# Start of a hybrid encoder step: warm-up matmuls, first weights in three pieces, later squares, the index-key unit moved

## The chip, the cores and the metric

The program runs on one core of a Trainium2 chip. The metric is the device time of one execution in microseconds (us), as the median over several executions.

## What is computed

The reference is one step of a two-layer encoder on 512 prompt rows and 128 sample rows (8 sequences of 16), 640 rows in all, each 1024 wide. Layer 0 mixes with sparse attention, layer 1 with a gated MLP; after each mixer come a convolutional FFN and a gated addition. The change touches only the very first stage, the projection of layer 0:

```python
def rms_norm(x, g):
    y = xf * lax.rsqrt(jnp.mean(xf * xf, axis=-1, keepdims=True) + EPS)
    return y * g
...
z = h @ w_in                                  # h = rms_norm(x, norm_mix[0])
q, k, v = z[..., :O_Q], z[..., O_Q:O_K], z[..., O_K:O_V]
qi, ki, wi = z[..., O_V:O_QI], z[..., O_QI:O_KI], z[..., O_KI:]
...
s = einsum('bqhd,bkd->bqhk', qi, ki)          # indexer: which keys each query keeps
```

## The kernel before

Five engines run programs written out by hand. They meet at semaphores alone, and each works its own list strictly in order. Every matrix product is cut into units of 256 output columns (the table UNITS). Products are made exact enough by splitting each operand into a high and a low half: ScalarE (ACT) copies a weight piece to `w_hi` (`split_hi`, L1109), VectorE (DVE) subtracts that from the raw weights to give `w_lo` (`split_lo`, L1438), and TensorE (PE) adds three products, high by high, high by low and low by high. Raw weights of a unit come through one of two buffers `w_raw`, so unit 2 can only be loaded once unit 0 has been split. x is treated the same way in eight chunks of 128 features: `operand_hi` on ACT (L1112) and `operand_lo` on DVE (L1444).

The first stage has nine units: 0, 2 are indexer queries, 1 (KI) the index keys, 3 to 8 queries, keys and values. For units 0, 2 and so on, `product_a` runs on PE in two steps: j=0 makes four tiles of 128 rows (96 matmuls of 128x256), j=1 the fifth (24 matmuls). Unit 0 takes x chunk by chunk as it arrives (L763). Unit 1 is narrow (72 columns) and has its own function, `product_ki`: 48 matmuls of 72x320 (L826), a copy to SBUF by ACT (`z_ki`, L1176), and five transposes back (L833), followed by the ten transposes of unit 0's result (`turn`, L890).

The norm is applied late: x goes into the products unnormed, and each row of a result is scaled by `rcol` when ACT drains it out of PSUM (L1188). To get `rcol`, ACT squares the chunks of x (`square_x`, L1119), DVE adds them up (`add_square`, L1469), PE sums over partitions (`col_stats`, L869, called from `extra` after j=0 of unit 0), DVE and ACT make the inverse root (L1450, L1128 with a load of ACT's function table, L1452 to L1456). Only two square buffers exist, so the square of chunk n waits for the sum of chunk n-2.

SyncE (SP) issues the loads. After the first ones it waits until all of x has been split and squared (`squared` of chunk 7, L469), since the cached index keys that come next lie in the same SBUF as x; then it issues `qeq`, four loads of index keys, and only behind them the weights of units 2, 3 and on (L450). GpSimd (POOL) makes `w_lo` of unit 1 (L1795).

`project(i)` is the list of ACT, and another function of that name the list of DVE, for unit i:

```python
    def project(i):                      # ACT, before
        if 1 <= i < V:
            split_hi(i + 1)
        if i == 0:
            root_col("mix0")
            act.wait_ge(col_inv, n_col_inv["mix0"])
...
            pe.wait_ge(free_act, n_free_act[u - 1, j])   # PE, before unit u, step j
```

Of the kernel before, what the change touches and what calls it, by code (L numbers as in the profile page):

```python
# [26 lines left out]
P = 128  # L27
D = 1024
KC = D // P
# [65 lines left out]

V_BANK = (0, 1, 4, 2, 3)
# [6 lines left out]
def bass_hybrid_step(nc, weights, xT_in, pT_in, gains_in, qkgain_in, rope_in, ident_in, onehot_in, qeq_in,  # L103
                     keyT_in, val_in, kidxT_in, pastT_in, convw_in, vgain_in, spat_in, spat_s_in, sbias_in,
                     yT_out, k_out, v_out, ki_out, gv_out, conv_out):
    with ExitStack() as ctx:
# [153 lines left out]
        s_w0, w0_hi, w0_lo = sem("s_w0"), sem("w0_hi"), sem("w0_lo")  # L260
# [13 lines left out]
        X_LOADS = [(0, 1), (1, 2), (2, 4), (4, 6), (6, 8)]  # L274
# [161 lines left out]
        def _(sp):  # L436
# [16 lines left out]
            half = KC // 2 * WU  # L453
            first = weights[OFFSET[0]:OFFSET[1]].rearrange("(p c) -> p c", p=P)
            sp.dma_start(xT[:, 0:1, :], xT_in[:, 0:1, :]).then_inc(s_x[0], 16)
            sp.dma_start(w_raw[0][:, 0:half], first[:, 0:half]).then_inc(s_w0, 16)
            sp.dma_start(xT[:, 1:2, :], xT_in[:, 1:2, :]).then_inc(s_x[1], 16)
            sp.dma_start(w_raw[0][:, half:], first[:, half:]).then_inc(w_loaded[0], 16)
            for i in range(2, len(X_LOADS)):
                n0, n1 = X_LOADS[i]  # L460
                sp.dma_start(xT[:, n0:n1, :], xT_in[:, n0:n1, :]).then_inc(s_x[i], 16)
            sp.dma_start(ident[:, :], ident_in).then_inc(s_const, 16)
# [228 lines left out]
        def _(pe):  # L691
            def free(u, j):

                if u - 1 in by_proj:
                    pe.wait_ge(proj_ready, n_proj_ready[int(UNITS[u - 1][0][3]), KC - 2 + j])
                elif u - 1 in by_act:
                    pe.wait_ge(free_act, n_free_act[u - 1, j])
                elif u - 1 in wide:
                    pe.wait_ge(free_act, n_free_act[u - 1, V_BANK.index(2 * j + 1)])
                elif u >= 1:  # L700
                    pe.wait_ge(free_dve, n_free_dve[u - 1, j])
# [40 lines left out]
            def product_a(u, hi, lo, ready=None):  # L742

                w = WIDTH[u]
                wh = w_hi(u)[:, 0:KC * w].rearrange("p (k c) -> p k c", k=KC)
                wl = w_lo(u)[:, 0:KC * w].rearrange("p (k c) -> p k c", k=KC)
                if u:
                    lower_part(pe, u)
                for j, tiles in enumerate((range(4), (4,))):
                    free(u, j)  # L750
                    if u == INDEX_AFTER + 1 and j:
                        pe.wait_ge(relu_p_ready, len(n_relu_p_ready))
                    if ready and j == 0:
                        for k in range(KC):
                            if u == 0 and k == 0:
                                pe.wait_ge(w0_lo, 1)
# [60 lines left out]
            def product_ki(u, hi, lo):  # L817
# [4 lines left out]
                free(u, 0)  # L822
                for k in range(KC):
                    for n, (w, x) in enumerate(((wh, hi), (wh, lo), (wl, hi))):
                        for i in range(2):
                            last = pe.matmul(psum[0:WKI, i, 0:T // 2], w[:, k, :], x[:, k, i * T // 2:(i + 1) * T // 2],  # L826
                                             start=(k == 0 and n == 0), stop=(k == KC - 1 and n == 2))
                last.then_inc(product, 1)
                extra(u, 0)
                free(u, 1)  # L830
                pe.wait_ge(free_act, n_free_act[u, 0])
                for t in range(TT):
                    last = pe.transpose(psum[:, 2, WKI * t:WKI * t + WKI], z_ki[0:WKI, P * t:P * t + P],  # L833
# [100 lines left out]

            for i in range(9):
# [161 lines left out]
        def _(act):  # L1097
# [33 lines left out]
            for n in range(KC):  # L1131
                act.wait_ge(x_load[n], 16)
                operand_hi("mix0", n, a_hi_0, xT[:, n, :], 0)
                if n == 0:
                    act.wait_ge(s_w0, 16)
                    act.activation(w_hi(0)[:, 0:WU * KC // 2], w_raw[0][:, 0:WU * KC // 2], ACT.Copy).then_inc(w0_hi, 1)
                if n == 1:
                    act.wait_ge(w_loaded[0], 16)
                    act.activation(w_hi(0)[:, WU * KC // 2:], w_raw[0][:, WU * KC // 2:], ACT.Copy)\
                       .then_inc(w_hi_ready, 1)  # L1140
# [21 lines left out]
            def project(i):  # L1162

                if 1 <= i < V:
                    split_hi(i + 1)
                if i == 0:
                    root_col("mix0")
# [6 lines left out]
                if i == KI:  # L1174
                    act.wait_ge(product, n_product[i, 0])
                    act.activation(halves(z_ki[0:WKI, :]), psum[0:WKI, 0:2, 0:T // 2], ACT.Copy).then_inc(free_act, 1)  # L1176
                    act.wait_ge(product, n_product[i, 1])
                    for t in range(TT):
                        last = act.activation(dst[:, t, 0:WKI], psum[:, 2, WKI * t:WKI * t + WKI], ACT.Copy,
# [244 lines left out]
        def _(dve):  # L1424
# [47 lines left out]
            for n in range(KC):  # L1472
                dve.wait_ge(x_load[n], 16)
                operand_lo("mix0", n, a_hi_0, a_lo_0, xT[:, n, :], 0)
                if n >= 2:
                    add_square(n - 2)
                if n == 0:
                    dve.wait_ge(w0_hi, 1)
                    dve.tensor_tensor(w_lo(0)[:, 0:WU * KC // 2], w_raw[0][:, 0:WU * KC // 2],
                                      f32(w_hi(0)[:, 0:WU * KC // 2]), ALU.subtract).then_inc(w0_lo, 1)  # L1480
                if n == 1:
                    dve.wait_ge(w_hi_ready, n_w_hi_ready[0])
                    dve.tensor_tensor(w_lo(0)[:, WU * KC // 2:], w_raw[0][:, WU * KC // 2:],
                                      f32(w_hi(0)[:, WU * KC // 2:]), ALU.subtract).then_inc(w_lo_ready, 1)
            add_square(KC - 2)
            add_square(KC - 1)
# [51 lines left out]
            def project(i):  # L1538
                if 1 <= i < V and i + 1 not in by_pool:
                    split_lo(i + 1)  # L1540
                if i == 0:
# [3 lines left out]
                    dve.memset(q_scale[0:32, :], SCALE).then_inc(q_scale_ready, 1)  # L1545
                if i == INDEX_AFTER:
# [427 lines left out]
```

## Time and profile before

| what | value |
|---|---|
| median of 3 executions | 1621.02 us (1620.56 to 1623.76) |
| the profiled execution | 1623.26 us, of which the span is 1621.5 us |
| mean granted TensorE clock | 0.995 of full |
| PE busy, share of the span | 98% |
| DVE, ACT, POOL busy | 57%, 39%, 10% |

The span runs from the first to the last instruction. Times in rows are microseconds from the span's start. Busy time of PE is modelled at a matmul's end, so a busy PE is not PE at its peak. In the clock columns 1.00 is 2.4 GHz and 0.50 is 1.2 GHz, the two levels.

### The profile page before, as it was taken

How to read it: one execution, taken by the hardware profiler on the slowest of the kernel's cores; microseconds unless marked ns; L12 is line 12 of the kernel's file. 1: busy time of each engine (PE TensorE's matmuls, PEld its weight loads, DVE VectorE, ACT ScalarE, POOL GpSimd, SP SyncE). 2: the span in 40 equal slices, each digit the busy share in tenths (PEclk: the TensorE clock that was granted, in tenths of full speed). 3: DMA queues.
4: the chain of work that ended last, by engine and by line, in shares of the span. 5: the costliest groups of instructions: out<-in, count | busy, mean ns of one | idle time of the engine just before them, and what ended most of it. 6: DMA issues, size and time to landing. Idle time of an engine off the chain costs nothing.

```text
span 1621.5 us, 25447 instructions
## 1 busy us (share of the span) xinstructions
PE 1583.5 (98%) x10897; PEld 1518.7 (94%) x10906; DVE 926.7 (57%) x1303; ACT 626.6 (39%) x958; POOL 165.5 (10%) x269
## 2 busy tenths in 40 slices
PE   7899899999999999999999999999999999999998
PEld 7579766899999999999999899999999999999998
DVE  5478897536663466346657535546652666256643
ACT  5448556533331333223444442333321333123441
POOL 1000000021110011001112100121100110001200
PEclk9999999999999999999999999999999999999999
DMA  6102571122212122221222222322222122221221
GB/s 224 57 27 79 187 298 69 50 79 78 77 62 97 53 79 79 79 78 65 92 79 87 91 77 76 108 78 78 69 89 78 53 79 79 79 78 59 100 93 49
DMA packets 28002, 141.40 MB, mean 87 GB/s; under 512 B 3457, under 2 KB 7169, under 8 KB 15217
## 3 DMA queue, kind: packets, MB, share of 16 engines
q1 hardware_dynamic: 26096, 131.61, 23.0%
q10 hardware_dynamic: 1024, 5.35, 0.9%
q0 software_dynamic: 768, 2.81, 0.5%
q8 instruction: 86, 1.41, 0.3%
q14 instruction: 28, 0.22, 0.0%
HBM read 134.19 MB, written 5.43 MB: 86 GB/s over the span
## 4 chain that ended last, share of the span: by engine, by line
PE 93%; DVE 4%; ACT 1%; issue 1%; DMA 1%; SPq 0%; POOL 0%; DVEq 0%; ACTq 0%
PE psum L713 75%; PE psum L774 7%; PE psum L793 3%; PE psum L852 2%; DVE stat L1387 1%; DVE score_p L1516 1%; DVE best L1510 1%; PE psum L659 1%; PE psum L629 1%; PE psum L576 1%; PE psum L609 1%; PE psum L928 1%; DMA xT<-in_xT 1%; PE psum L890 0%; PE psum L826 0%
## 5 line engine op out<-in xcount | busy, mean ns | idle before, releaser
L713 PE MATMUL psum<-a_hi,w_hi 128*128 128x320 f32 (+2 forms) x1440 | 329.5, 310 | 0.4
L713 PE MATMUL psum<-a_lo,w_hi 128*128 128x320 f32 (+2 forms) x1440 | 328.0, 309 | 0.0
L713 PE MATMUL psum<-a_hi,w_lo 128*128 128x320 f32 (+2 forms) x1440 | 327.9, 309 | 0.0
L713 PE MATMUL psum<-g_hi,w_hi 128*128 128x320 f32 (+2 forms) x1312 | 299.6, 309 | 0.4
L713 PE MATMUL psum<-g_hi,w_lo 128*128 128x320 f32 (+2 forms) x1312 | 298.8, 309 | 0.0
L713 PE MATMUL psum<-g_lo,w_hi 128*128 128x320 f32 (+2 forms) x1312 | 298.8, 309 | 0.0
L1438 DVE TENSOR_TENSOR w_lo<-w_raw,w_hi 128x2048 fp32r<-128x2048 f32 (+1 forms) x101 | 227.1, 2248 | 109.5 <-ACT w_hi L1109 109.1
L1109 ACT ACTIVATE w_hi<-w_raw 128x2048 fp32r<-128x2048 f32 (+2 forms) x102 | 189.5, 1858 | 185.0 <-PE psum L713 172.1
L713 PEld LDWEIGHTS psum<-a_hi,w_hi 128*128 128x128 f32 x1440 | 250.7, 188 | 1.8 <-issue 1.1
L713 PEld LDWEIGHTS psum<-a_hi,w_lo 128*128 128x128 f32 x1440 | 251.2, 188 | 0.0
L713 PEld LDWEIGHTS psum<-a_lo,w_hi 128*128 128x128 f32 x1440 | 251.0, 188 | 0.0
L713 PEld LDWEIGHTS psum<-g_hi,w_hi 128*128 128x128 f32 x1312 | 230.0, 188 | 1.4 <-issue 1.1
L713 PEld LDWEIGHTS psum<-g_hi,w_lo 128*128 128x128 f32 x1312 | 230.1, 188 | 0.0
L713 PEld LDWEIGHTS psum<-g_lo,w_hi 128*128 128x128 f32 x1312 | 230.0, 188 | 0.0
L1268 ACT ACTIVATE conv<-conv_in,convw 128x656 f32<-128x656 f32 x88 | 82.5, 937 | 293.5 <-DVE conv_in L1695 293.5
L1629 DVE TENSOR_TENSOR xT<-psum,xT 128x640 f32<-128x640 f32 x64 | 52.7, 823 | 191.2 <-PE psum L713 190.8
L1694 DVE TENSOR_TENSOR conv_in<-psum,inv_rms 128x512 f32<-128x512 f32 x88 | 60.6, 688 | 153.4 <-PE psum L713 153.4
L1755 POOL COPY tails<-conv_in 128x18 f32<-128x18 f32 x88 | 44.2, 502 | 654.5 <-DVE conv_in L1695 654.5
L774 PE MATMUL psum<-w_hi,a_hi 128*128 128x256 f32 x288 | 83.0, 288 | 0.0
L774 PE MATMUL psum<-w_lo,a_hi 128*128 128x256 f32 x288 | 82.2, 285 | 0.0
L774 PE MATMUL psum<-w_hi,a_lo 128*128 128x256 f32 x288 | 82.1, 285 | 0.0
L1702 DVE SCALAR_TENSOR_TENSOR conv<-conv_in,convw,conv 128x656 f32<-128x656 f32 x88 | 79.4, 902 | 3.1
(229 smaller groups left out, 1832.5 us busy)
## 6 DMA issues: line engine op xcount, KB each, us to landing
w_raw<-in_weights SPq DMA_DIRECT2D x89, 1024.0 KB, 4.8
key_b<-in_keyT SPq DMA_DIRECT2D x8, 1024.0 KB, 11.0
w_raw<-in_weights SPq DMA_DIRECT2D x8, 768.0 KB, 4.2
w_raw<-in_weights SPq DMA_DIRECT2D x10, 512.0 KB, 4.4
val_b<-in_val ACTq DMA_DIRECT2D x5, 1024.0 KB, 6.1
val_b<-in_val SPq DMA_DIRECT2D x3, 1024.0 KB, 10.9
xT<-in_xT SPq DMA_DIRECT2D x2, 1280.0 KB, 6.8
out_yT<-xT SPq DMA_DIRECT2D x8, 320.0 KB, 2.2
```

What stands on the lines that cost most here:

```text
L576: pe.matmul(psum[:, 2 + half, 0:w], qiT[rows, h // 2, P * j:P * j + P], kiT[rows, 0:w], start=True, stop=True).then_inc(idx_p_ready, 1)
L713: last = pe.matmul(psum[:, 2 * j + bank, 0:t1 - t0], w[:, k, P * j:P * j + P], x[:, k, t0:t1], start=(k == 0 and n == 0), stop=(k == K - 1 ...
L774: last = pe.matmul(out, x[:, k, P * t:P * t + P], ww[:, k, :], start=(k == 0 and n == 0), stop=(k == KC - 1 and n == 2))
L793: last = pe.matmul(psum[:, V_BANK[t], :].rearrange("p (a c) -> p a c", a=2), x[:, k + KC // 2 * end, P * t:P * t + P], ww[:, :, k, :], sta ...
L852: last = pe.matmul(psum[:, 2 * (c % 2) + i, 0:T // 2], w[:, k, P * c:P * c + P], x[:, k, i * T // 2:(i + 1) * T // 2], start=(k == 0 and n ...
L1109: act.activation(w_hi(u)[:, 0:n], w_raw[u % 2][:, 0:n], ACT.Copy).then_inc(w_hi_ready, 1)
L1268: act.activation(co[j][:, :], ci[j][:, 2:2 + CW], ACT.Identity, bias=convw[:, l, ch, 3:4], scale=convw[:, l, ch, 2:3])\
L1438: dve.tensor_tensor(w_lo(u)[:, 0:n], w_raw[u % 2][:, 0:n], f32(w_hi(u)[:, 0:n]), ALU.subtract)\
L1629: dve.tensor_tensor(xn, bank2(j, T // 2), xn, ALU.add).then_inc(free_dve, 1)
L1694: dve.tensor_tensor(halves(ci[j][:, 2:2 + TP]), bank2(j, 256), halves(inv_rms[:, 0:TP]), ALU.mult)
L1702: dve.scalar_tensor_tensor(out=co[j][:, :], in0=ci[j][:, 0:CW], scalar=convw[:, l, ch, 0:1], in1=co[j][:, :], op0=ALU.mult, op1=ALU.add).t ...
L1755: ins = pool.tensor_copy(tails[:, j * FC + c, :].rearrange("p (i e) -> p i e", e=2), padded(conv_in[c % 2][j], NB + 1))
```

## The change

The numbers below are line numbers before, unless said otherwise.

- PE starts with 18 matmuls of `ones` by `ones` (128x128, fp32) into bank 6, as soon as POOL has written `ones`.
- The weights of unit 0 come in three pieces (chunks 0-1, 2-3, 4-7) instead of two, each split by itself; x comes in six loads instead of five. SP issues two more loads.
- ACT squares chunk n-4 behind chunk n instead of n-2; the last four squares come behind the split of unit 1's weights. DVE's sums follow.
- `extra` calls `col_stats` after j=1 of unit 0 instead of after j=0.
- The index-key unit writes banks 6 and 7, no longer waits for the drain of unit 0, and its transposes (`turn_ki`) come after the first row tile of unit 2. Unit 2 waits for the drain of unit 0.
- ACT's split of unit 2's weights moves from `project(1)` to `project(0)`, ahead of `root_col`. DVE's moves from `project(1)` to `project(0)`, behind `q_scale`.

```diff
+AHEAD = 18
...
-                    pe.wait_ge(free_act, n_free_act[u - 1, j])
+                    pe.wait_ge(free_act, n_free_act[0 if u - 1 == KI else u - 1, j])
...
+                        if u == KI + 1 and t == 0:
+                            turn_ki()
...
                 lower_part(pe, u)
-                free(u, 0)
...
-                            last = pe.matmul(psum[0:WKI, i, 0:T // 2], w[:, k, :], x[:, k, i * T // 2:(i + 1) * T // 2],
+                            last = pe.matmul(psum[0:WKI, 6 + i, 0:T // 2], w[:, k, :], x[:, k, i * T // 2:(i + 1) * T // 2],
                                              start=(k == 0 and n == 0), stop=(k == KC - 1 and n == 2))
                 last.then_inc(product, 1)
-                extra(u, 0)
-                free(u, 1)
+
+            def turn_ki():
+
+                u = KI
                 pe.wait_ge(free_act, n_free_act[u, 0])
...
-                if name == "qkv" and i == j == 0:
+                if name == "qkv" and i == 0 and j == 1:
                     pe.wait_ge(s_const, 16 * 5)
...
+            pe.wait_ge(s_const_pool, 1)
+            for _ in range(AHEAD):
+                pe.matmul(psum[:, 6, 0:P], ones[:, :], ones[:, :], start=True, stop=True)
...
-                if n >= 2:
-                    square_x("mix0", n - 2)
+                if n < 3:
+                    k0, k1 = W0_PARTS[n]
+                    cols = slice(WU * k0, WU * k1)
+                    act.wait_ge(s_w0[n] if n < 2 else w_loaded[0], 16)
+                    act.activation(w_hi(0)[:, cols], w_raw[0][:, cols], ACT.Copy).then_inc(w0_hi if n < 2 else w_hi_ready, 1)
+                if n >= 4:
+                    square_x("mix0", n - 4)
             split_hi(1)
-            square_x("mix0", KC - 2)
-            square_x("mix0", KC - 1)
+            for n in range(KC - 4, KC):
+                square_x("mix0", n)
...
-                if 1 <= i < V:
+                if 2 <= i < V:
                     split_hi(i + 1)
                 if i == 0:
+                    split_hi(2)
                     root_col("mix0")
...
-                if 1 <= i < V and i + 1 not in by_pool:
+                if 2 <= i < V and i + 1 not in by_pool:
                     split_lo(i + 1)
...
                     dve.memset(q_scale[0:32, :], SCALE).then_inc(q_scale_ready, 1)
+                    split_lo(2)
```

ACT's list from the last squares of x to the drain of the index keys. `z` is the drain of a unit scaled by `rcol`, `w_hi<-w_raw 128x2048` the split of unit 2's weights. Before:

```order
L1119 ACTIVATE square<-xT 128x640 x2
L1148 ACTIVATE ident_b<-ident 128x128
L1128 ACT_TABLE_LOAD
L1128 ACTIVATE rcol<-rcol 128x5
L1188 ACTIVATE z<-psum,rcol 128x256 x5
L1109 ACTIVATE w_hi<-w_raw 128x2048
L1176 ACTIVATE z_ki<-psum 72x640
```

The same place with the change:

```order
L1131 ACTIVATE square<-xT 128x640 x4
L1158 ACTIVATE ident_b<-ident 128x128
L1121 ACTIVATE w_hi<-w_raw 128x2048
L1140 ACT_TABLE_LOAD
L1140 ACTIVATE rcol<-rcol 128x5
L1199 ACTIVATE z<-psum,rcol 128x256 x5
L1187 ACTIVATE z_ki<-psum 72x640
```

The split of unit 2's weights now stands ahead of the table load, of the root and of unit 0's drain.

PE's list between the index-key unit and unit 2, with the semaphores that a row waits for. Before:

```order
L826 MATMUL psum<-a_hi_0,w_lo_01 72x320 x2
L833 MATMUL psum<-ident,z_ki 128x72 [waits free_act]
L833 MATMUL psum<-ident,z_ki 128x72 x4
L890 MATMUL psum<-ident,z0 128x128 [waits q_scale_ready,col_ms,z_done]
L890 MATMUL psum<-ident,z0 128x128 x4
L890 MATMUL psum<-ident,z0 128x128 [waits z_done]
L890 MATMUL psum<-ident,z0 128x128 x4
L774 MATMUL psum<-w_hi_00,a_hi_0 128x256 [waits free_act,w_lo_ready]
```

The end of the index-key unit with the change:

```order
L833 MATMUL psum<-a_hi_0,w_hi_01 72x320 x2
L833 MATMUL psum<-a_lo_0,w_hi_01 72x320 x2
L833 MATMUL psum<-a_hi_0,w_lo_01 72x320 x2
L780 MATMUL psum<-w_hi_00,a_hi_0 128x256 [waits free_act,w_lo_ready]
L780 MATMUL psum<-w_lo_00,a_hi_0 128x256
L780 MATMUL psum<-w_hi_00,a_lo_0 128x256
```

And the place 24 matmuls later, at the end of unit 2's first row tile:

```order
L780 MATMUL psum<-w_lo_00,a_hi_0 128x256
L780 MATMUL psum<-w_hi_00,a_lo_0 128x256
L842 MATMUL psum<-ident,z_ki 128x72 [waits free_act]
L842 MATMUL psum<-ident,z_ki 128x72 x4
L899 MATMUL psum<-ident,z0 128x128 [waits q_scale_ready,col_ms,z_done]
L899 MATMUL psum<-ident,z0 128x128 x4
L899 MATMUL psum<-ident,z0 128x128 [waits z_done]
L899 MATMUL psum<-ident,z0 128x128 x4
L780 MATMUL psum<-w_hi_00,a_hi_0 128x256
```

The first matmul of unit 2 now stands directly behind the index-key unit, and the fifteen transposes stand inside unit 2.

DVE's list around the norm with the change; `w_lo_00` is the low half of unit 2's weights:

```order
L1480 TENSOR_TENSOR square_sum<-square_sum,square 128x640 x5
L1461 TENSOR_SCALAR rcol<-psum 128x5
L1463 RECIPROCAL rcol<-rcol 128x5
L1464 TENSOR_TENSOR rcol<-rcol 128x5
L1465 TENSOR_TENSOR rcol<-rcol 128x5
L1466 TENSOR_SCALAR rcol<-rcol 128x5
L1467 TENSOR_TENSOR rcol<-rcol 128x5
L1556 TENSOR_SCALAR q_scale<-psum 128x1
L1557 MEMSET q_scale 32x1
L1449 TENSOR_TENSOR w_lo_00<-w_raw0,w_hi_00 128x2048
```

The low half of unit 2 now follows the norm's steps directly; before, the six rotations of unit 0 stood between the two. Five sums now stand together behind the last low half of x, where three stood.

## Rows read from the trace of the kernel before

**Rows 1.** The page: busy time by engine, and the chain that ended last.

```profile
PE 1583.5 (98%) x10897; PEld 1518.7 (94%) x10906; DVE 926.7 (57%) x1303; ACT 626.6 (39%) x958; POOL 165.5 (10%) x269
PE 93%; DVE 4%; ACT 1%; issue 1%; DMA 1%; SPq 0%; POOL 0%; DVEq 0%; ACTq 0%
```

**Rows 2.** The chain in order of time, 23 to 51 us: start, length, what.

```profile
23.82 1.28 PE psum L869 x10
25.10 4.47 PE psum L774 x24
29.57 7.00 PE psum L826 x48
36.59 0.71 ACT z_ki L1176
...
39.04 11.51 PE psum L774 x96
```

**Rows 3.** Timeline, PE: index-key transposes, unit 2's first matmul. Start, length, engine, what, [idle before].

```profile
37.44 0.51 PE L833 MATMUL psum<-ident,z_ki 72*128 72x72 f32 x5 [0.88 <-ACT z_ki L1176]
...
38.80 0.36 PE L774 MATMUL psum<-w_hi,a_hi 128*128 128x256 f32 x1
```

**Rows 4.** Timeline, ACT: weights of unit 2, then the norm.

```profile
21.86 1.28 ACT L1128 ACT_TABLE_LOAD   x1
25.41 0.21 ACT L1128 ACTIVATE rcol<-rcol 128x5 f32<-128x5 f32 x1 [2.27 <-DVE rcol L1450]
26.67 1.57 ACT L1188 ACTIVATE z<-psum,rcol 128x256 f32<-128x256 f32 x4 [1.06 <-DVE rcol L1456]
...
31.78 1.93 ACT L1109 ACTIVATE w_hi<-w_raw 128x2048 fp32r<-128x2048 f32 x1 [1.70 <-DMA w_raw<-in_weights]
```

**Rows 5.** Timeline, DVE: end of the norm's steps, low half of unit 2's weights.

```profile
26.76 0.06 DVE L1545 MEMSET q_scale<- 32x1 f32 x1
...
33.74 2.29 DVE L1438 TENSOR_TENSOR w_lo<-w_raw,w_hi 128x2048 fp32r<-128x2048 f32 x1 [1.99 <-ACT w_hi L1109]
```

**Rows 6.** Timeline, SP: what it issues behind its wait for the last square.

```profile
21.73 0.33 SPq L470 DMA_DIRECT2D qeq<-in_qeq  x1
22.10 2.54 SPq L477 DMA_DIRECT2D kidx_b<-in_kidxT  x4
24.68 21.77 SPq L450 DMA_DIRECT2D w_raw<-in_weights  x4
```

**Rows 7.** DMA issues at 24.7 us (unit 2's weights): queue, size, us to landing.

```profile
w_raw<-in_weights SPq DMA_DIRECT2D x1, 1024.0 KB, 7.1
```

**Rows 8.** DMA issues at 3.4 us (x chunks 4 and 5).

```profile
xT<-in_xT SPq DMA_DIRECT2D x1, 640.0 KB, 9.0
```

**Rows 9.** Timeline, ACT: split of unit 1's weights, last square.

```profile
18.95 0.67 ACT L1109 ACTIVATE w_hi<-w_raw 128x576 fp32r<-128x576 f32 x1
...
20.90 0.74 ACT L1119 ACTIVATE square<-xT 128x640 f32<-128x640 f32 x1 [0.65 <-DVE square_sum L1469]
```

**Rows 10.** Timeline, DVE: low halves of x and sums of squares, single instructions.

```profile
17.73 0.88 DVE L1444 SCALAR_TENSOR_TENSOR a_lo<-xT,gains,a_hi 128x640 fp32r<-128x640 f32 x1
...
19.26 0.88 DVE L1444 SCALAR_TENSOR_TENSOR a_lo<-xT,gains,a_hi 128x640 fp32r<-128x640 f32 x1
20.05 0.81 DVE L1469 TENSOR_TENSOR square_sum<-square_sum,square 128x640 f32<-128x640 f32 x1
...
20.97 1.87 DVE L1469 TENSOR_TENSOR square_sum<-square_sum,square 128x640 f32<-128x640 f32 x1
```

**Rows 11.** Timeline, POOL: low half of unit 1's weights.

```profile
19.70 2.46 POOL L1795 TENSOR_TENSOR w_lo<-w_raw,w_hi 128x576 fp32r<-128x576 f32 x1 [18.65 <-ACT w_hi L1109]
```

**Rows 12.** Windows of PE: stretch, its length, PE busy (instructions), granted clock, DMA share, GB/s.

```profile
25.70:29.11 3.41, 3.41 (x18) 0.51 1.04 246
63.25:70.07 6.82, 5.86 (x20) 0.50 0.00 0
```

**Rows 13.** Timeline, ACT: the first table load and the activation behind it.

```profile
1.26 1.28 ACT L1100 ACT_TABLE_LOAD   x1 [1.26 <-PEq L1955]
2.55 0.20 ACT L1100 ACTIVATE warm<-eps 128x1 f32<-128x1 f32 x1
```

More of the change, by code:

```diff
@@ L259, in bass_hybrid_step @@
         w_hi_ready, n_w_hi_ready = sem("w_hi_ready"), counts(range(NU))
-        s_w0, w0_hi, w0_lo = sem("s_w0"), sem("w0_hi"), sem("w0_lo")
+        s_w0, w0_hi, w0_lo = [sem("s_w0a"), sem("s_w0b")], sem("w0_hi"), sem("w0_lo")
         w_lo_ready, n_w_lo_ready = sem("w_lo_ready"), counts([u for u in range(NU) if u not in by_pool])
@@ L273, in bass_hybrid_step @@
         summed, n_summed = sem("summed"), counts(norm_keys)
-        X_LOADS = [(0, 1), (1, 2), (2, 4), (4, 6), (6, 8)]
+        X_LOADS = [(0, 1), (1, 2), (2, 3), (3, 4), (4, 6), (6, 8)]
+        W0_PARTS = [(0, 2), (2, 4), (4, 8)]
         s_x = [sem(f"s_x{i}") for i in range(len(X_LOADS))]
@@ L451, in load_unit, with load_x @@
                              weights[OFFSET[u]:OFFSET[u + 1]].rearrange("(p c) -> p c", p=P)).then_inc(w_loaded[u % 2], 16)
-            half = KC // 2 * WU
             first = weights[OFFSET[0]:OFFSET[1]].rearrange("(p c) -> p c", p=P)
[L455 to L459, printed above, removed]
+            def load_x(i):
                 n0, n1 = X_LOADS[i]
                 sp.dma_start(xT[:, n0:n1, :], xT_in[:, n0:n1, :]).then_inc(s_x[i], 16)
+            for i, (k0, k1) in enumerate(W0_PARTS):
+                load_x(i)
+                cols = slice(WU * k0, WU * k1)
+                sp.dma_start(w_raw[0][:, cols], first[:, cols]).then_inc(s_w0[i] if i < 2 else w_loaded[0], 16)
+            for i in range(len(W0_PARTS), len(X_LOADS)):
+                load_x(i)
             sp.dma_start(ident[:, :], ident_in).then_inc(s_const, 16)
@@ L754, in product_a @@
                         for k in range(KC):
-                            if u == 0 and k == 0:
-                                pe.wait_ge(w0_lo, 1)
+                            if u == 0 and k in (0, 2):
+                                pe.wait_ge(w0_lo, 1 + k // 2)
                             if u == 0 and k == KC // 2:
@@ L1133, in _ @@
                 operand_hi("mix0", n, a_hi_0, xT[:, n, :], 0)
[L1134 to L1140, printed above, removed]
-                if n >= 2:
-                    square_x("mix0", n - 2)
+                if n < 3:
+                    k0, k1 = W0_PARTS[n]
+                    cols = slice(WU * k0, WU * k1)
+                    act.wait_ge(s_w0[n] if n < 2 else w_loaded[0], 16)
+                    act.activation(w_hi(0)[:, cols], w_raw[0][:, cols], ACT.Copy).then_inc(w0_hi if n < 2 else w_hi_ready, 1)
+                if n >= 4:
+                    square_x("mix0", n - 4)
             split_hi(1)
-            square_x("mix0", KC - 2)
-            square_x("mix0", KC - 1)
+            for n in range(KC - 4, KC):
+                square_x("mix0", n)
             act.wait_ge(s_const_pool, 2)
@@ L1175, in project @@
                     act.wait_ge(product, n_product[i, 0])
-                    act.activation(halves(z_ki[0:WKI, :]), psum[0:WKI, 0:2, 0:T // 2], ACT.Copy).then_inc(free_act, 1)
+                    act.activation(halves(z_ki[0:WKI, :]), psum[0:WKI, 6:8, 0:T // 2], ACT.Copy).then_inc(free_act, 1)
                     act.wait_ge(product, n_product[i, 1])
                     for t in range(TT):
-                        last = act.activation(dst[:, t, 0:WKI], psum[:, 2, WKI * t:WKI * t + WKI], ACT.Copy,
+                        last = act.activation(dst[:, t, 0:WKI], psum[:, 3, WKI * t:WKI * t + WKI], ACT.Copy,
                                               scale=rcol[:, 4, t:t + 1])
@@ L1474, in _ @@
                 operand_lo("mix0", n, a_hi_0, a_lo_0, xT[:, n, :], 0)
[L1475 to L1486, printed above, removed]
+                if n < 3:
+                    k0, k1 = W0_PARTS[n]
+                    cols = slice(WU * k0, WU * k1)
+                    if n < 2:
+                        dve.wait_ge(w0_hi, n + 1)
+                    else:
+                        dve.wait_ge(w_hi_ready, n_w_hi_ready[0])
+                    dve.tensor_tensor(w_lo(0)[:, cols], w_raw[0][:, cols], f32(w_hi(0)[:, cols]), ALU.subtract)\
+                       .then_inc(w0_lo if n < 2 else w_lo_ready, 1)
+                if n >= 4:
+                    add_square(n - 4)
+            for n in range(KC - 4, KC):
+                add_square(n)
             def rotate(zz, heads, width, half, tab, tables=None):
```

2 lines of the change are left out of this document (1 added, 1 removed).

## The prediction

> **What bounds the kernel now.** I read the page first: PE is busy for 98% of the span and stands for 93% of the chain that ended last [rows 1]. A delay of PE at the start is therefore a delay of the end, us for us, unless PE waits for something else there. So the second view is the chain in order of time over the first 55 us [rows 2]. It shows PE held up twice between unit 0 and unit 2. The sum of the squares ends so late that the ten small matmuls of the norm start at 23.82; behind them unit 0's second step takes 4.47 us for 24 matmuls, though unit 2 does 96 in 11.51 us, 0.12 each, which would be 2.9. The granted clock says why: 0.51 from 25.70 to 29.11 [rows 12], the lower level, after PE had waited for the squares and then done only one-column matmuls. Then come 48 matmuls of the index keys in 7.00 us, a wait for ACT's copy and fifteen transposes, and unit 2 starts at 38.80 [rows 2, 3].
>
> The third view is the timeline of ACT, DVE and SP, because there a second chain leads to the same instant. SP issues `qeq` at 21.73, as soon as the last square of x is done (20.90 + 0.74), then four loads of index keys, and at 24.68 the weights of unit 2 [rows 6, 9]. These land 7.1 us later, at 31.78 [rows 4, 7]. ACT splits them until 33.71, DVE until 36.03 [rows 4, 5]. So now unit 2's weights are ready 2.8 us before PE gets to them, and the norm was done long before, at 26.8. The reader should see two strands: a PE strand that ends at 38.80 and a weights strand that ends at 36.03.
>
> **The change, part by part.**
>
> *PE strand.* It gets shorter. The last sum still ends near 23.7 (below), so the norm's matmuls still start at about 23.8 and take 1.28 us; but the 24 matmuls of unit 0's second step now lie ahead of them, and nothing stands between them and the index keys: 23.8 + 1.28 + 7.00 = 32.1 [rows 2]. The ones matmuls, the weights in three pieces and the two extra loads only move things ahead of 23.8. Unit 0 is 120 matmuls of 0.12 us, 14.4 us, so PE is in time for 23.8 if it begins unit 0 by 9.4. I cost them at nothing, from both sides: if PE starts sooner, it waits at the norm or in front of unit 2; if the ones matmuls overrun, each us costs one at 32.1, and up to about 40 that is covered by the wait in front of unit 2. Even the index keys wholly at the lower level, 14 us, would end at 39.1.
>
> *Weights strand.* It gets longer, and this decides. ACT's list now has the split of unit 2's weights ahead of the root. ACT works in order, so the root, which could run at 25.4, waits for weights that land at 31.78. DVE in turn has unit 2's low half behind the norm's steps, which need that root. What ran side by side becomes one row: landing 31.78, split 1.93, table load 1.28 (it ran at 21.86, hidden behind the wait for the sums; now it is behind the split and nothing covers it), from the root's start to the last of the norm's steps on DVE 26.82 - 25.41 = 1.41, low half 2.29 [rows 4, 5]; with four handovers of 0.03 that is **38.8**. The drain of unit 0 starts 1.26 after the root and takes 1.57, so it is done about 0.9 before and costs nothing. With the same landing, unit 2 would start just when it does now, and the PE strand's 6.7 us become a wait of PE. This term is 0.0 us.
>
> *When the weights land.* The last square gates SP, behind that wait are queued `qeq`, the index keys and the weights of units 2 and 3, and none of them changes. In front of the gate, the transfer of x chunks 4 and 5 is issued at about 3.4 and lands 9.0 us later, at 12.4 [rows 8], with the same bytes ahead of it. ACT's high half takes it to about 13.3; DVE then does a low half and a sum per chunk, 1.53 us apart (17.73 to 19.26) [rows 10], the first sum being a short copy. The low half of chunk 7 ends at about 18.4, against 20.14 now. But then three sums (3, 4, 5) stand between it and the last square, where one stands now. One of these pays for POOL. Now the sum that follows directly on a low half takes 0.81, but the next, which starts after a pause while POOL makes unit 1's low half (19.70 to 22.16), takes 1.87 [rows 10, 11]. That slow sum lies behind the gate today. With the change ACT splits unit 1 after the square of chunk 3, about a us sooner than at 18.95 [rows 9], POOL starts at about 18.4, and the first sum after a pause is number 4, in front of the gate. So 18.4 + 0.72 + 1.97 (20.87 to 22.84) + 0.92 = 22.0 against 20.87: **+1.2 us** for the square, the loads and unit 2. Bounds: +0.1 if no sum ahead of the gate is stretched, +2.2 if two are. I take 1.2, since the row has one. Number 7 then ends near 23.7, as used above.
>
> The Trainium skill, "SBUF — State Buffer", section "SBUF: two separate sides", says that DVE operations with two SBUF inputs and GpSimd operations share a port pair under an exclusive lock, held for the whole instruction. By that rule POOL's step cannot be had for free and some sum must stand still for it; a reading without the rule, in which the slow sum belongs to its place in the list, would put it behind the gate and the sum below at 3.1. The trace agrees with the lock in this: only one sum is slow, by 1.05 us, inside POOL's step.
>
> *Transposes.* The fifteen transposes took from 37.44 to 38.80, 1.36 us, ahead of unit 2 [rows 3]. They now stand behind its first row tile, where PE is again the bound, so they come on top of 38.8: **+1.4 us**. They wait for nothing: the copy of the index keys and the rotations of unit 0 (DVE, behind the low half) are done 2 us after unit 2 starts, and the first tile takes longer.
>
> *Clock.* PE waits from 32.1 to 40.0 and starts unit 2 after that. In this trace a wait of PE with thin work behind it was followed by one stretch at 1.2 GHz, which cost 4.47 - 2.9 = 1.6 us on 24 matmuls [rows 2, 12]. Unit 2's first tile has just 24. I take **+1.6 us**. Bounds: nothing, if the clock is back at once, and 3.4, if it stays low as from 63.25 to 70.07 (6.82 us at half) [rows 12].
>
> Everything after unit 2's first tile moves as one: the next loads, splits and drains all hang on instructions shifted by the same amount, and PE's list is full until about 54.
>
> **Sum.** 0.0 + 1.2 + 1.4 + 1.6 = **+4.2 us**. Against the profiled execution (span 1621.5, time 1623.26) that is a span of 1625.7 and a time of 1627.5. That execution lies 2.2 above the median shown, 1621.02; on the median the forecast is **1625.2 us**. About 0.2%, 3.2 us, is what a measurement of this kernel can tell from no change, so this is slower, but not by far.
>
> **Rivals.**
>
> 1. *One of the two soft terms is missing.* No sum is stretched ahead of the gate (+3.1, 1624.1), or the clock is back at once (+2.6, 1623.6); with both, +1.5, 1622.5. For it: POOL's recorded span is rough, and the wait of 0.88 us ahead of 37.44 was followed by matmuls at 0.12 us each, at the full clock [rows 2, 3]. Against: both effects exist in this trace under like conditions. All of these are within 0.2%. Chance 0.32.
>
> 2. *Faster: the weights come sooner.* Place: SP's issue behind the last square. If they landed by 25.0, unit 2 could follow the index keys at 32.1 without a wait: 32.1 + 1.4 - 38.80 = -5.3, 1615.7. Each us of landing counts one; without a cold clock the change breaks even at a landing of 30.4, and beats 0.2% from 27.1 on, that is, with the last square 4.7 us sooner. Against: even with no sum stretched, DVE's list puts that square no earlier than now, and SP's order is the same. Chance 0.04.
>
> 3. *Heavier.* The clock stays low for two stretches, as from 63.25: 1.2 + 1.4 + 3.4 = +6.0, 1627.0. For it: PE's wait in front of unit 2, 7.9 us, is the longest so far, and transposes follow. Chance 0.05.
>
> 4. *The table load on the path is dearer than its own length*, with ACT empty for as long again, 1.28: +5.5, 1626.5. Against: the first load of the kernel ends at 2.54 and the next activation starts at 2.55 [rows 13]. Chance 0.02. The Trainium skill, "ScalarE: Activation LUTs", section "What ACT_TABLE_LOAD costs", gives about 1.38 us of drain on top of 1.28 for a switch; the row shows the 1.28 and no drain behind it, and the row decides.
>
> **How the numbers follow.** Forecast 0.57, rivals 0.32, 0.04, 0.05, 0.02. Slower by over 0.2%: the forecast less its lower edge, where the gate slips by under 0.3 (0.04), with rivals 3 and 4: 0.60. Within 0.2%: rival 1 and that edge: 0.36. Faster: rival 2: 0.04. The range leaves out rival 2 and the far ends of rivals 1 and 3: from +0.9 to +6.2, 1621.9 to 1627.2.
>
> **What would show it.** In the profile of the changed kernel: ACT's split of 128x2048 stands at 32 to 33 us and directly behind it the table load, `rcol` and `z`; PE's first matmul of unit 2 at 39.9 to 40.1, released by DVE's `w_lo`, with an idle time of 6 to 8 us before it; the one slow sum now ahead of the last square, which ends near 22.8; a granted clock near 0.5 in the first us of unit 2; the transposes behind its first 24 matmuls; the index keys' 48 matmuls from about 25.1. I am wrong if unit 2 starts well before 38 (then the root did not wait for the weights), or if the early gain of PE is still there at 55 us.

## The result, and the profile after

The changed kernel took **1627.04 us** in the median of 20 executions (1626.25 to 1629.55). The kernel before, run beside it, took 1623.02 us in the median of 20. The ratio is **1.0027** with a 95% interval from 1.0022 to 1.0033: 3.6 to 5.4 us slower. The forecast was 1625.2 us, made as 4.2 us on top of 1621.02.

The page of the changed kernel stands against [rows 1]. PE's busy time is 8.1 us longer; most of that is the matmuls on ones, which fill PE from 1.07 us on for 7.24 us:

```profile
PE 1591.6 (98%) x10942; PEld 1525.3 (94%) x10942; DVE 927.6 (57%) x1304; ACT 626.9 (39%) x959; POOL 165.4 (10%) x269
PE 92%; DVE 4%; issue 1%; ACT 1%; DMA 1%; SPq 0%; POOL 0%; DVEq 0%; ACTq 0%
```

The chain in order of time is the view to read here, beside [rows 2]. Between 19 and 40 us PE has gone from it (start, length, what):

```profile
18.43 0.82 DVE square_sum L1480
...
19.35 1.88 DVE square_sum L1480
...
21.32 0.84 DVE square_sum L1480
...
22.18 0.75 ACT square L1131
...
25.90 7.14 DMA w_raw<-in_weights
...
34.98 1.28 ACT L1140
...
36.28 0.22 ACT rcol L1140
...
37.62 2.30 DVE w_lo L1449
...
39.96 5.28 PE psum L780 x24
45.24 0.31 PE psum L842 x5
45.55 1.09 PE psum L899 x10
46.65 8.63 PE psum L780 x72
```

The reader sees one row of work without a gap: last square, SP's issues, the weights' landing, ACT's split, the table, the root, the norm, the low half. Only then may PE begin unit 2, at 39.96 against 38.80 [rows 3]. The landing takes as long as before, 7.1 us [rows 7]. The slow sum, 1.88, is now ahead of the last square, where [rows 10] had its 1.87 behind it. The split is a full row on ACT's timeline, behind a long wait for the weights, and POOL's step begins with the first of the three sums:

```profile
33.06 1.91 ACT L1121 ACTIVATE w_hi<-w_raw 128x2048 fp32r<-128x2048 f32 x1 [9.94 <-DMA w_raw<-in_weights]
```

```profile
18.45 2.09 POOL L1808 TENSOR_TENSOR w_lo<-w_raw,w_hi 128x576 fp32r<-128x576 f32 x1 [17.40 <-ACT w_hi L1121]
```

On PE's own timeline the norm's matmuls and the index keys come first. Unit 2's first matmul has a long wait in front of it, with its releaser in the bracket; behind it the matmuls are 0.21 us apart, where 0.12 is usual:

```profile
24.07 1.28 PE L878 MATMUL psum<-ones,square_sum 128*128 128x1 f32 x10 [0.54 <-DVE square_sum L1480]
25.20 0.50 PE L833 MATMUL psum<-a_hi,w_hi 128*72 128x320 f32 x2
...
31.94 0.46 PE L833 MATMUL psum<-a_hi,w_lo 128*72 128x320 f32 x2
39.96 0.58 PE L780 MATMUL psum<-w_hi,a_hi 128*128 128x256 f32 x1 [7.57 <-DVE w_lo L1449]
40.34 0.41 PE L780 MATMUL psum<-w_lo,a_hi 128*128 128x256 f32 x1
40.55 0.41 PE L780 MATMUL psum<-w_hi,a_lo 128*128 128x256 f32 x1
```

PE's window of that stretch (length, PE busy and instructions, PEld, DVE, ACT, POOL busy, granted clock, DMA share, GB/s) stands at the lower of the two levels, 1.2 GHz, for 10.25 us, to within 0.4 us of the end of unit 2's first tile:

```profile
34.59:44.84 10.25, 4.88 (x23) 4.88 (x24) 4.72 (x14) 4.38 (x9) 0.00 (x0) 0.50 0.32 106
```

**Where the 4.7 us at 55 us come from.** The 96 matmuls of unit 2's first four tiles ended at 50.55 (39.04 + 11.51, [rows 2]) and now end at 55.27 (46.65 + 8.63). Of the 4.72 us between them 1.16 is the later start (39.96 - 38.80) and 1.40 the transposes inside (0.31 + 1.09). The rest, 2.16, is the first tile: it takes 5.28, and before, from the same first matmul, it took 50.55 - 38.80 - 8.63 = 3.12. In the index stage that follows, the stretches at the lower clock lie elsewhere than before and the shift rises to 5.8 for a while; from 77 to 190 us it is 4.8. At 195 to 205 us this execution has two stretches at the lower clock where the one of before has one, and the shift becomes 5.6, which is that of the spans, 1627.1 against 1621.5. A second profile of the changed kernel (experiment 7) has 1.53 + 1.41 + 1.41 = 4.35 at the same place, with a first tile of 4.53, and 4.0 at the end. The weights in three pieces and the six loads of x were never taken out by themselves; these sums leave nothing for them.

### The profile page after: what moved, and what is told of

Read it like the earlier page. It is cut to its first block, busy times and chain, and to the rows that moved or that the text cites. A ratio compares the mean times of both kernels' runs of the same rounds, so it can differ in the third digit from the quotient of the medians.

```text
span 1627.1 us, 25531 instructions
## 1 busy us (share of the span) xinstructions
PE 1591.6 (98%) x10942; PEld 1525.3 (94%) x10942; DVE 927.6 (57%) x1304; ACT 626.9 (39%) x959; POOL 165.4 (10%) x269
## 3 DMA queue, kind: packets, MB, share of 16 engines
q8 instruction: 86, 1.41, 0.3%
## 4 chain that ended last, share of the span: by engine, by line
PE 92%; DVE 4%; issue 1%; ACT 1%; DMA 1%; SPq 0%; POOL 0%; DVEq 0%; ACTq 0%
PE psum L719 75%; PE psum L780 6%; PE psum L801 3%; PE psum L861 2%; DVE stat L1398 1%; DVE score_p L1528 1%; DVE best L1522 1%; PE psum L635 1%; PE psum L665 1%; PE psum L582 1%; PE psum L615 1%; PE psum L937 1%; PE psum L899 1%; DMA xT<-in_xT 1%; DMA w_raw<-in_weights 0%
```

## The experiments

Each is compared with executions of the kernel before on the same chip in the same series. All edits are to the changed kernel unless said otherwise.

**1. ACT's and DVE's steps put back** where they stood: the split behind the root, the low half behind the rotations. All else stays changed.

```diff
-                if 2 <= i < V:
+                if 1 <= i < V:
...
-                    split_hi(2)
...
-                if 2 <= i < V and i + 1 not in by_pool:
+                if 1 <= i < V and i + 1 not in by_pool:
...
-                    split_lo(2)
```

> The changed kernel with one part undone: the split of unit 2's weights stands behind the norm's root again on ScalarE, and its low half behind unit 0's steps on VectorE. One-row theory (landing of unit 2's weights, split, table load, root, norm's steps, low half follow one another and set unit 2's start): the root runs at about 26, the low half ends 4.3 us after the landing, so unit 2 starts 2.6 us sooner than in the changed kernel, near 37.4, and the whole is 2 to 3 us below the changed kernel, still 1 to 3 us above before (transposes 1.4 and cold clock remain). Rival (TensorE's own list sets the start, the order of the splits does not matter): unit 2 starts at 39.9 as in the changed kernel, time within 0.5 us of it.

Measured: ratio 1.0019 (1.0010 to 1.0028). The chain of its profile:

```profile
25.71 7.46 DMA w_raw<-in_weights
...
33.19 1.92 ACT w_hi L1121
...
35.13 2.30 DVE w_lo L1448
...
37.48 4.92 PE psum L780 x24
```

With the norm beside the transfer again, the low half follows the split directly and unit 2 starts 2.5 us sooner, though the weights landed 0.1 us later. So the norm did stand in the row of the weights. What is left of the loss is the clock and the transposes. In the profile unit 2's first four tiles end 2.8 us sooner than in the changed kernel (52.44 against 55.27), as forecast; by the ratios the time is only 1.3 us lower, less than the 2 to 3 expected, and the intervals of the two ratios overlap.

**2. The weights of unit 2 issued ahead of SP's wait** for the last square:

```diff
+            load_unit(2)
             sp.wait_ge(op_lo, n_op_lo["mix0", KC - 1])
...
-            for u in range(2, INDEX_AFTER + 4):
+            for u in range(3, INDEX_AFTER + 4):
```

> The changed kernel, with the load of unit 2's weights issued ahead of SyncE's wait for the last square. One-row theory: the weights land before 19, the split runs at 23 as soon as unit 0's products are done, the low half ends near 30.3, and unit 2 follows the index-key unit without a wait at about 32.5; it is 7.4 us sooner than in the changed kernel and the first tile runs at the full clock (2.4 us less): about 9 us below the changed kernel, 4 to 5 us below before. Rival (the extra MB early delays x, or the loss lies in the transposes and the later stages): less than 3 us below the changed kernel.

Measured: 1618.7 us, ratio **0.9973** (0.9963 to 0.9982), faster than both kernels. Chain of its profile:

```profile
24.83 1.28 PE psum L879 x10
26.10 7.05 PE psum L834 x48
33.15 2.88 PE psum L781 x24
```

```profile
12.97 0.33 SPq L452 DMA_DIRECT2D w_raw<-in_weights  x1
```

The load is issued at 12.97 instead of 25.90, ACT splits the weights at 24.22 without waiting for them, and PE goes from the norm to the index keys to unit 2 without a gap. The first tile takes 2.88 us, so the low clock is gone with the wait. The norm starts at 24.83 instead of 24.07. The early load is not the cause: DVE's last low half of unit 0's weights already starts at 11.72 instead of 11.00, ahead of the issue at 12.97, and the profile of experiment 7 that has the early load too starts the norm at 23.78. So this execution was late already with the first weights; why stays open. The change was not bad in itself; it had been given its weights 13 us too late.

**3. The same early load in the kernel before**, with nothing else of the change.

```diff
+            load_unit(2)
             sp.wait_ge(op_lo, n_op_lo["mix0", KC - 1])
...
-            for u in range(2, INDEX_AFTER + 4):
+            for u in range(3, INDEX_AFTER + 4):
```

> The kernel before, with the load of unit 2's weights issued ahead of SP's wait for the last square, and nothing else of the change. Theory (in the kernel before, the strand of PE sets unit 2's start, and the new order of PE's work is worth its time only once the weights come early): unit 2 starts at 38.8 to 39.6, as before or a little later, since the load now shares the DMA engines with the last chunks of x; ratio to the kernel before between 1.000 and 1.0006. Rival (the whole gain of the changed kernel with the early load is that of the load alone): unit 2 near 33, ratio 0.997.

Measured: ratio 1.0002 (0.9993 to 1.0010). No gain of the early load alone shows in the times, as expected: the 0.3% of experiment 2 takes both, the new order and the early load. In the profile unit 2 starts at 37.55, not at 38.8 to 39.6:

```profile
23.31 1.29 PE psum L870 x10
...
27.89 7.20 PE psum L827 x48
...
37.55 11.51 PE psum L775 x96
```

The step that I had wrong there is the clock: the 24 matmuls behind the norm ran at the higher level, 0.12 us apart, while they took 4.47 us in the profile of before [rows 2]. PE had waited 0.95 us for the last sum here and 1.60 there, and the norm's matmuls started at 23.31 instead of 23.82; the index keys then waited for unit 0's drain. This execution's span is 1.8 us below the profile of before, the median only 0.5 us below the one beside it. Whether the early load has a part in that, and how often the clock falls at this place in the kernel before, is not shown.

**4. PE kept busy in front of unit 2**, with 30 matmuls of ones by ones into a free bank behind the index keys:

```diff
                     product_ki(i, a_hi_0, a_lo_0)
+                    for _ in range(30):
+                        pe.matmul(psum[:, 4, 0:P], ones[:, :], ones[:, :], start=True, stop=True)
```

> The changed kernel with 30 more matmuls of ones by ones into bank 4 between the index-key unit and unit 2, 0.24 us each, so that TensorE works through most of its wait. Clock theory: unit 2 starts at 39.9 as before, but its first 24 matmuls take 2.9 us and not 5.3; 2.0 to 2.6 us below the changed kernel. Rival (the slow first tile has another cause, such as weights or PSUM not ready): first tile still 5.3 us, time within 0.5 us of the changed kernel.

Measured: ratio 1.0018 (1.0009 to 1.0027). Its timeline of PE (which counts 60 for the 30 matmuls), chain and window:

```profile
32.29 6.86 PE L951 MATMUL psum<-ones 128*128 128x128 f32 x60
39.75 0.39 PE L780 MATMUL psum<-w_hi,a_hi 128*128 128x256 f32 x1 [0.60 <-DVE w_lo L1451]
```

```profile
39.75 3.14 PE psum L780 x24
```

```profile
34.59:44.84 10.25, 9.65 (x86) 9.46 (x86) 5.00 (x16) 5.77 (x16) 0.00 (x0) 1.00 0.31 106
```

The start is the same within 0.2 us, the clock of the same stretch is 1.00 instead of 0.50, and the first tile takes 3.14 instead of 5.28: **2.14 us** is the price of the clock, which agrees with the 2.16 above. This profile's span is 1627.1 all the same, since this execution has stretches at the lower clock from 197.96 to 204.79 and from 245.75 to 249.16; the ratio is 0.0009 below the changed kernel's, 1.5 us, where 2.0 to 2.6 were expected. The intervals overlap, so it is the profile that shows the gain, and not yet the times.

**5. POOL's low half of unit 1 held back** until sum number 5 is done:

```diff
+                pool.wait_ge(summed, n_summed["mix0", 5])
```

> The changed kernel, but POOL starts the low half of unit 1's weights only after sum number 5 of the squares. Theory (POOL's step holds the port that it shares with DVE, and the one sum that runs inside it is stretched by 1.05 us, ahead of the last square): the sum of 1.9 us moves behind the last square, that square ends near 21.9 instead of 22.92, the weights of unit 2 land near 32.0 instead of 33.03 and unit 2 starts near 38.9 instead of 39.96; the whole is 1.0 us shorter than the changed kernel, a ratio to the kernel before of 1.0021 instead of 1.0027. Rival (a sum ahead of the gate is slow for its place in the list, whatever POOL does): the sum of 1.9 us stays ahead of the last square, unit 2 starts at 40.0, ratio 1.0027.

Measured: ratio 1.0021 (1.0012 to 1.0030), unit 2 at 38.58. Chain, then the timelines of POOL and DVE:

```profile
18.21 0.83 DVE square_sum L1480
...
19.13 0.84 DVE square_sum L1480
...
20.06 0.84 DVE square_sum L1480
...
20.92 0.75 ACT square L1131
...
24.62 7.03 DMA w_raw<-in_weights
```

```profile
21.04 2.08 POOL L1809 TENSOR_TENSOR w_lo<-w_raw,w_hi 128x576 fp32r<-128x576 f32 x1 [19.98 <-DVE square_sum L1480]
```

```profile
21.92 1.87 DVE L1480 TENSOR_TENSOR square_sum<-square_sum,square 128x640 f32<-128x640 f32 x1
```

The slow sum goes where POOL's step goes: it is now the last one, behind the gate, and the three ahead of the last square take 0.83 to 0.84 each. The gate moves by 1.26 us (20.92 against 22.18), of which 0.22 is an earlier first sum (18.21 against 18.43) and 1.04 the stretch, and unit 2 moves with it. In both kernels the sum that begins just ahead of POOL's step is not stretched (18.43 against 18.45, 20.99 against 21.04); the next one is, by 1.04 us. The Trainium skill, "SBUF — State Buffer", section "SBUF: two separate sides", has this as an exclusive lock for a whole instruction. The trace agrees in that one sum, and only one, stands still beside POOL's step in both kernels. POOL's recorded step, 2.08 to 2.09 us, is longer than the stretch, so how long the lock itself was held is not shown.

**6. The root's table loaded ahead of time**, by a dummy root behind the last square. Run twice.

```diff
             act.activation(ident_b[:, :], ident[:, :], ACT.Copy).then_inc(s_const, 16)
+            act.activation(warm[:, :], eps[:, :], ACT.Sqrt)
```

> The changed kernel with ScalarE's function table for the root loaded by a one-column square root right behind the last square, ahead of the split of unit 2's weights. One-row theory: the load of 1.28 us leaves the row, unit 2 starts at 38.65 instead of 39.93, 1.0 to 1.4 us below the changed kernel. Rival (the load is hidden behind another wait, or the copies need their own table): no difference, or slower by a second load.

> The changed kernel with the root's table loaded by a dummy root behind the last square, the same kernel as in the first experiment on this, timed again. There unit 2 started at 38.40, 1.56 us sooner than in the changed kernel, and the span was 2.3 us shorter, but the median of 6 runs was no lower. Theory (the load of 1.28 us stands on the row of ACT and DVE that sets unit 2's start): ratio to the kernel before 1.0017 (1.56 of 1623 us below 1.0027). Rival (what is gained at unit 2 is given back later): unit 2 again at 38.4, ratio 1.0027.

Measured: unit 2 at 38.40 and at 38.12; ratios 1.0027 (1.0016 to 1.0039) and 1.0022 (1.0012 to 1.0032). In the second profile the root follows the split with no load between them:

```profile
32.64 0.03 ACT w_hi L1121
32.66 1.79 issue
34.45 0.20 ACT rcol L1140
```

Unit 2 starts 1.6 and 1.8 us sooner, of which 0.1 and 0.4 are weights that landed sooner (32.89 and 32.62 instead of 33.04). From the landing to unit 2 it is 5.5 us in both, where the changed kernel has 6.9: so 1.4 us left the row, the load's 1.28 and a little of the split. That they reach the end is not shown by the times: 1.0017 lies in both intervals, but so does 1.0027.

**7. No matmuls on ones** ahead of unit 0. Run twice, beside a second series of the changed kernel itself, and once more with the early load of experiment 2.

```diff
-AHEAD = 18
+AHEAD = 0
```

> The changed kernel without the 18 matmuls on ones ahead of unit 0. Theory (PE waits for some 7.5 us in front of unit 2 and what it gains or loses ahead of that is swallowed): unit 0 runs its first matmuls at the lower clock, its end slips by up to 1.5 us, the index keys end by up to that later, unit 2 still starts at 39.9 to 40.0; ratio to the kernel before 1.0027 as the changed kernel's. Rival (the early matmuls keep the clock up and are worth their time to the end): unit 2 later than 41, ratio 1.0035 or above.

> The changed kernel without the matmuls on ones, a second time. The first time unit 2 started at 39.68 in the profile (39.96 with them) and the start of the index phase was 0.4 us sooner, but the median of 5 runs was 2.4 us above the changed kernel's, and the profile lost 2.7 us between 219 and 312 us, with a granted clock of 0.5 from 249.03 to 252.45. Theory (nothing of the ones matmuls reaches the end; the loss belongs to where that execution had its low clock): ratio 1.0027 within 0.001, the profile's loss gone or at another place. Rival (the ones matmuls are worth 2.4 us to the end): ratio 1.004 or above again.

> The changed kernel itself once more, beside the next three on the same chip. Every theory: ratio to the kernel before 1.0027 (inside 1.0022 to 1.0033), unit 2's first matmul at 39.9 to 40.0 in the profile. It shows how far two series of the same kernel lie apart.

> The changed kernel with the load of unit 2's weights ahead of SP's wait and without the matmuls on ones. Here PE's wait in front of the index keys is only 0.56 us, so a loss of PE ahead of it would show. Theory (unit 0 starts sooner without the ones matmuls and runs its first ones at the lower clock, which cancels within the wait for the sums): unit 2 at 33.1 to 33.4, ratio 0.997 to 0.9977. Rival (the ones matmuls are worth their time): unit 2 at 34 or later, ratio 0.9985 or above.

Measured: 1.0044 (1.0032 to 1.0057) and 1.0039 (1.0025 to 1.0053) without the ones, 1.0031 (1.0019 to 1.0042) for the changed kernel again, and 0.9976 (0.9967 to 0.9986) with the early load and without the ones. Chains: without ones the first time, without ones the second time, the changed kernel again:

```profile
39.68 5.14 PE psum L780 x24
```

```profile
39.69 5.49 PE psum L780 x24
```

```profile
40.33 4.53 PE psum L780 x24
```

And with the early load, without ones:

```profile
32.11 2.88 PE psum L781 x24
```

Unit 2 starts no later without the ones, so my mechanism held up to 60 us. But the median is higher in both series, by 2.4 us against the first series of the changed kernel and by 1.7 us against the one beside it, which I had not expected: both ratios lie above the 1.0037 that the theory allowed. The intervals of the two kernels of the same series overlap. The two profiles put the excess in different places, each for the most part at a stretch of low clock. Against the first profile of the changed kernel, the first loses 0.9 us by 211 us and 1.9 more by 254 us, with a clock of 0.5 from 249.03 to 252.45, and nothing from there to 312. The second loses 2.0 us in the index stage, with 0.5 from 69.01 to 79.25, and has 1.2 of it back by 216 us. With the early load no difference of the ones shows in the times (0.9976 against 0.9973), but unit 2 started at 32.11, not at the 33.1 to 33.4 expected: the sums, and with them the norm, came 1.05 us sooner than in experiment 2. Whether the ones matmuls change how often the clock falls later, and how, stays open. The changed kernel's second profile missed its expectation by 0.3 us: unit 2 at 40.33, since the weights took 7.51 us to land.

**8. Early load, and the norm's small matmuls inside the index keys' unit**, behind its second chunk, so that PE does not wait for the last sum:

```diff
+            load_unit(2)
...
+                    if k == 1:
+                        extra(0, 2)
...
-                if name == "qkv" and i == 0 and j == 1:
+                if name == "qkv" and i == 0 and j == 2:
```

> The changed kernel with the load of unit 2's weights ahead of SP's wait, and with the norm's eleven small matmuls inside the index keys' unit, behind its second chunk, instead of ahead of it. Theory (in the kernel with the early load PE waits 0.56 us for the last sum ahead of the norm; with work in front of it this wait goes): the index keys' unit starts at 24.0, unit 2 at 32.5 instead of 33.15, ratio 0.9969 instead of 0.9973; the small matmuls still take their 1.14 us. Rival (the root, now later, holds the low half of unit 2's weights past 32.5): unit 2 at 33 or later, released by DVE.

Measured: **1616.4 us**, ratio **0.9965** (0.9952 to 0.9977), the best version here. Its chain is PE alone from 18 to 48 us:

```profile
20.78 2.88 PE psum L781 x24
23.66 1.76 PE psum L834 x12
25.42 0.11 PE psum L911
25.53 1.01 PE psum L881 x10
26.54 5.33 PE psum L834 x36
31.87 2.88 PE psum L781 x24
```

Unit 2 starts at 31.87, 0.6 us ahead of what was expected: the index keys' unit starts at 23.66, not 24.0, and it takes 8.2 us with the small matmuls inside, where I had reckoned 8.5. The first theory holds; DVE holds nothing up: its low half ends at 30.6. The interval overlaps that of experiment 2, and the sums began 0.5 us sooner here than there (18.67 against 19.18), so the times alone do not show what the edit is worth. The profile does better: its last sum ends at 24.25, and with the norm and the whole index keys behind that (1.28 and 7.05, as in experiment 2) unit 2 would have started at about 32.6, an estimate, instead of 31.87.

## Why the prediction was right or wrong

*PE strand: right, with no weight.* The norm's matmuls start at 24.07 (forecast 23.8) and the index keys at 25.20 (25.1). PE then had 7.57 us of nothing to do, as written. Experiment 7 shows that unit 2 does not start later when the ones are gone.

*Weights strand, 0.0 by itself: right.* The forecast for equal landing was 38.8, and with the gate 40.0; the profile has 39.96, with the rows in the forecast order and directly behind each other. Experiment 1 takes the norm out of the row and gets 2.5 us; experiment 6 takes out the table. The best evidence is the time from the weights' landing to unit 2's first matmul. It is 6.92 to 6.93 us in all six profiles with the whole row, however early or late the landing (31.65 to 33.41), 5.50 to 5.51 in the two without the table load, and 4.31 with the norm put back. The forecast's row had 7.0 (38.8 - 31.78).

*The gate, +1.2: right.* One sum was stretched, number 4; the last square ended at 22.93 (forecast 22.8) and unit 2 started 1.16 us later. Experiment 5 moves the slow sum behind the gate, which comes 1.26 us sooner, 1.04 of it by the stretch that is gone.

*Transposes, +1.4: right*, 1.40.

*Clock, +1.6: right in mechanism, and a size that differs from execution to execution.* It measured 2.16 from the first profiles and 2.14 by experiment 4, where the forecast was 0.5 too low: in that execution the clock fell during PE's wait and stayed down for nearly the whole first tile, so nearly all 24 matmuls paid. In the second profile of the same kernel the first tile took 4.53, so the price was 4.53 - 3.12 = 1.41. In all eight profiles in which PE waits idle in front of unit 2 the tile took 4.53 to 5.49, a price of 1.4 to 2.4. I had priced it by the one stretch of [rows 12], which covers 3.41 of the 4.47 us there. That 1.6 lies in the range is in part luck, since one stretch could not show how far it spreads; the bound of 3.4 held. The two profiles' sums are 4.72 and 4.35 for the forecast 4.2.

*From the sum to the time: this step failed.* With "on the median the forecast is **1625.2 us**" it took the median of three executions, 1621.02, as the base of the sum, and the range was laid around the same base. Over 20 executions the kernel before has 1623.02, so the base was 2.0 us too low. The difference, 4.2 us against 4.0 by the medians and 4.4 by the ratio, was nearly right; the absolute time is 1.8 us too low for this reason, and 1627.04 lies at the upper edge of the range, 1621.9 to 1627.2. The other reckoning in the same paragraph, from the profiled execution, gave a span of 1625.7 and a time of 1627.5. The text even named the profiled execution as 2.2 above the median, and one of the three lay higher still, at 1623.76; it should have asked which was the odd one.

*The rivals.* Rival 1, a soft term missing, fell: both terms are there. Rival 2 did not happen, but its mechanism holds: it priced weights in time at 5.3 us below before (1615.7 us, on the base that was too low), and experiment 2, which gives them in time, is 4.4 us below by its ratio; experiment 8, with a further edit, is 5.7 below. Rival 3 priced the clock at 3.4, and it was 1.4 to 2.4. Rival 4, a table load dearer than its length, fell: load at 34.98 with 1.28, root at 36.28, and without the load the row is 1.4 us shorter (experiment 6). The Trainium skill, "ScalarE: Activation LUTs", section "What ACT_TABLE_LOAD costs", would have put some 1.4 us of drain there besides the 1.28; no row shows it.

## What to carry to other kernels

When work moves ahead of something on an engine that works in order, ask what the moved step itself waits for: here the split waits for a transfer whose issue nobody moved, and everything behind it on two engines waited too. Shortening the bounding engine's strand pays only if the other strand to the same instant is shortened with it; the early load alone showed no gain, the changed kernel alone lost 0.27%, and both together gained 0.27%. And a median of three is no base for a forecast of a few permille: look at the spread first, and forecast the difference.

## What was not expected of the hardware

The spread between executions of one kernel goes with the granted clock. Of the changed kernel's 20 executions the seven with a mean clock of 0.995 took 1626.25 to 1626.76 us, the seven with 0.994 took 1626.58 to 1627.99, the three with 0.993 took 1628.27 to 1628.82, and the three with 0.991 or 0.992 took 1628.52 to 1629.55. The low stretches come mostly in the same stages but not in the same number. In the index stage, where the work is the same, experiment 2 had one long stretch and experiment 8 a short one (windows of PE, columns as above):

```profile
57.69:71.34 13.65, 11.97 (x34) 4.55 (x36) 6.15 (x12) 4.74 (x12) 0.66 (x2) 0.50 0.16 38
```

```profile
57.22:60.63 3.41, 3.04 (x8) 0.88 (x7) 1.98 (x4) 1.22 (x3) 0.00 (x0) 0.50 0.00 0
```

From the first `relu_p` to `score_s` on ACT the stage took 43.9 us in the one and 40.5 in the other. A single profile can therefore be off by 3 us by its clock alone, in a stage that the edit does not touch; a part of the gap between these two experiments' medians may be that.

Also new: a long wait of PE can cost twice. Besides the 7.57 us of the wait itself in front of unit 2, the first tile behind it ran 2.1 us longer at the lower clock, and in experiment 4's profile matmuls on data that nobody reads, put into the wait, bought these back.
